# Leaving out the products of zeros that TensorE runs while it waits, in a two-layer MLA and RWKV-7 encoder

## The chip, the cores and the metric

One Trainium2 chip, one of its cores. The time is device microseconds of one execution of the whole program; three executions were timed, and one more was taken with the hardware profiler. TensorE (PE) has a granted clock of two levels, 2.4 GHz (shown as 1.00) and 1.2 GHz (shown as 0.50). The other engines are VectorE (DVE), ScalarE (ACT), GpSimd (POOL) and SyncE (SP), which issues the loads. Where a line number stands with an L, it is the line of the kernel as the profile names it.

## What is computed

`x` is 256 tokens by 1024, float32, and passes two layers:

```
x += 1/2 * SwiGLU_1(rms(x))                       # 1024 -> 2816 -> 1024
p  = rms(x) @ W_in
y_mla  = MLA(p[:, :416])                          # 8 heads, 96 wide keys, 64 wide values, chunk-causal mask
y_rwkv = RWKV7(p[:, 416:])                        # 8 heads of 64, a state carried over the 256 tokens
x += concat(rms(y_mla)*beta_a, rms(y_rwkv)*beta_r) @ W_out
x += 1/2 * SwiGLU_2(rms(x))
```

In MLA the queries and keys come from two small latents, are normed and rotated, and a softmax over masked scores weighs the values. In RWKV-7 each token updates a 64 by 64 state per head with a decay, a rank-one correction and a rank-one addition.

## The kernel before

All products are made of split operands: each float32 weight and activation is held as a rounded high part and the rest (`whi`, `wlo`, `xhi`, `xlo`), and `three` (L1236 to L1239) multiplies high by high, high by low and low by high. Weights stream through a ring of three slots `raw`: SP loads a block, ACT rounds it (L536), DVE subtracts (L719). In the four feed-forward parts TensorE is fed without a break.

Between the two feed-forward parts of a layer stands the mixing stage. Each engine has one order of work written out by hand; engines meet by counted semaphores (`mix_pe`, `mix_dve`, `mix_act`, `mix_pool`, each step with a name), and an engine that waits holds all that is behind it. The parts of the stage that matter here, in TensorE's order, with the times of the first layer in the profiled execution:

- The products with the columns of `W_in`, up to some 276 us. Then sums over the latents (L1397 to L1399, one column each), the gate product (L1404, L1405), a small transpose (`peT`, L1410), and the spreading of the latents' inverse roots over the partitions (`latb`, L1269).
- `kvup` (L1426 to L1428): 12 products of 512 columns. They wait for `lat_lo`, the last of a chain that runs `latb` on TensorE, `lat_n` on DVE (L964), a rounding on ACT (L646) and a subtraction on DVE (L967). Then the bonus sums (`bsum`, L1433, four of 512 columns) and `qup` (L1444 to L1446, 24 of 384 columns). DVE copies the keys out of `kvup`'s banks (L977) once the last of `kvup` is done.
- The Gram matrices `g1` and `g2` of the 16 pairs of chunk and heads (`both`, L1250: two 64 by 64 halves). DVE masks them and forms the start of a triangular inverse (L1000, L1004, L1007), and TensorE waits. Then `ti0`, `ti1`, `tb` and the five levels of the inverse, up to 357 us.
- Attention. 32 transposes of queries and keys (`qkT`), which DVE copies out (L1076); the scores in two halves of four heads (`sc0`, `sc1`, L1520 and L1522); DVE masks and takes maxima, ACT takes exponentials (`ex0`, `ex1`, L680); then per half 12 transposes of the probabilities (`pt0`, `pt1`, L1244), DVE's copies of them (L1105), and 12 products with the values, each run as two (`pv0`, `pv1`, L1540 to L1542). ACT's `ex1` waits for `pt0`, DVE's copy for `pt0` or `pt1`, and `pv` for that copy.
- The scan, four chunks `c`, each a chain that goes back and forth between TensorE and DVE: `x{c}`, DVE's copy (L1147), `u{c}`, DVE's copy (L1151), `s{c}`, DVE's decay (L1162), with the outputs `y{c}` and the first half of `x{c+1}` behind `s{c}` on TensorE.
- The output products, while DVE norms the scan's result (from L1167 on).

In the waits of this order stand calls of `keep_clock(b, n)`: `n` products of a 128 by 512 tile of zeros (bfloat16), into a bank that is free at that time:

```
for _ in range(n):
    mm(bank[b][:], zeros[:, 0:P], zeros[:], start=True, stop=True)
```

There are 2 before `peT`, 5 before `kvup`, 8 before the scores, 14 before `pt0`, 8 before `pv0`, and twice 3 in each of the scan's four chunks: 61 a layer. 12 more stand at the program's start, before TensorE's wait for the constants, while SP's first loads are under way. That is 134 in all. Nothing reads what they write.

Of the kernel before, what the change touches and what calls it, by code (L numbers as in the profile page):

```python
# [34 lines left out]
P = 128  # L35
# [218 lines left out]
def build(nc, x, par, w, consts, out):  # L254
    with ExitStack() as ctx:
        def sb(name, shape, dt=F32):
            return ctx.enter_context(nc.sbuf_tensor(name, shape, dt))
# [4 lines left out]
        bank = [ctx.enter_context(nc.psum_tensor(f"bank{i}", [P, 512], F32)) for i in range(8)]  # L262
# [22 lines left out]
        zeros = sb("zeros", [P, 512], BF16)  # L285
# [946 lines left out]
        def _(pe):  # L1232
            mm = nc.tensor.matmul
# [7 lines left out]
            def turn(out, in_):  # L1241

                n = in_.shape[0]
                return nc.tensor.transpose(out, in_, ident[0:n, 0:n])  # L1244

            def both(out, lhs, rhs, start, stop, **kw):


                for half in (LO, UP):
                    ins = mm(out[half], lhs[half], rhs[half], start=start, stop=stop, **kw)  # L1250
                return ins
# [29 lines left out]
                    ins = spread_rows(bank[b0][:, P * n:P * (n + 1)], n)  # L1281
                ins.then_inc(st.sem, st.step("rb"))

            def keep_clock(b, n):

                for _ in range(n):
                    mm(bank[b][:], zeros[:, 0:P], zeros[:], start=True, stop=True)  # L1287

            def split_ready(b):
                pe.wait_ge(lo_ready, b.number + (RING + 1))  # L1290

# [56 lines left out]
            def mixing(l):  # L1348
                def blk(name):
                    b = mix_block(l, name)  # L1350
                    split_ready(b)
                    return b
# [4 lines left out]
                for i, t in enumerate(tiles):  # L1357
                    b = blk(t)
# [20 lines left out]
                    if t == "g1":  # L1379
                        pe.wait_ge(mix_act.sem, mix_act.at(l, "kksq"))  # L1380
                        heads = con("onesbd")[:, 0:P:64]
                        for j in range(8):
                            ins = mm(bank[4][:, 2 * j:2 * j + 2], sc[:, P * j:P * (j + 1)], heads, start=True,
                                     stop=True)
# [4 lines left out]
                b = blk("pe")  # L1389
# [5 lines left out]
                for t in range(2):  # L1395
                    n = slice(P * t, P * (t + 1))
# [8 lines left out]
                    ins = mm(o, g2b[96:128, P * j:P * (j + 1)], lora[96:128, 2, :], start=False, stop=True)  # L1405
                ins.then_inc(mix_pe.sem, mix_pe.step("gup"))
                pe.wait_ge(mix_act.sem, mix_act.at(l, "pe_T"))
                keep_clock(2, 2)
                for t in range(2):
                    ins = nc.tensor.transpose(bank[2][:, ROPE * t:ROPE * (t + 1)],  # L1410
                                              scaled[96:128, 1, P * t:P * (t + 1)], ident[96:128, 96:128])
# [3 lines left out]
                    ins = spread_rows(bank[3][:, P * j:P * (j + 1)], j)  # L1415
                ins.then_inc(mix_pe.sem, mix_pe.step("latb"))

                keep_clock(0, 5)
                b = blk("kvup")
                pe.wait_ge(mix_dve.sem, mix_dve.at(l, "lat_lo"))  # L1420
                pe.wait_ge(mix_act.sem, mix_act.at(l, "pe"))
                for t in range(2):
                    n = slice(P * t, P * (t + 1))
# [8 lines left out]
                for j in range(2):  # L1432
                    ins = mm(bank[5 + 2 * j][:], con("onesbd"), rT[:, 512 * j:512 * (j + 1)], start=True,  # L1433
                             stop=True)
                ins.then_inc(mix_pe.sem, mix_pe.step("bsum"))
                for hf in range(2):
                    if hf:
                        pe.wait_ge(mix_dve.sem, mix_dve.at(l, "bonus"))
                    b = blk(f"qup{hf}")
                    for t in range(2):  # L1440
                        o, n = bank[4 + 2 * t + hf][:, 0:384], slice(P * t, P * (t + 1))
# [24 lines left out]
                for b in range(2):  # L1466
                    for j in range(8):
# [3 lines left out]
                             start=True, stop=False, skip_group_check=True)  # L1471
# [40 lines left out]
                    ins.then_inc(mix_pe.sem, mix_pe.step(f"qkT{i}"))  # L1512

                pe.wait_ge(mix_dve.sem, mix_dve.at(l, "qkT0"))
                keep_clock(0, 8)
                pe.wait_ge(mix_dve.sem, mix_dve.at(l, "qkT7"))
                for b in range(2):
                    for j in range(4):
                        h = 4 * b + j
                        mm(bank[3 * b][:, P * j:P * (j + 1)], qkT[0][0:QK, h, 0:P], qkT[1][0:QK, h, 0:P],  # L1520
                           start=True, stop=True)
# [1 line left out]
                                 qkT[0][0:QK, h, P:SEQ], qkT[1][0:QK, h, :], start=True, stop=True)  # L1523
                    ins.then_inc(mix_pe.sem, mix_pe.step(f"sc{b}"))
                for b in range(2):
                    keep_clock(6, (14, 0)[b])
                    pe.wait_ge(mix_act.sem, mix_act.at(l, f"ex{b}"))
                    if b:
                        pe.wait_ge(mix_dve.sem, mix_dve.at(l, "pt0"))
                    for m, bk in enumerate(((6, 7, 0), (3, 4, 5))[b]):  # L1530
                        for j in range(4):
                            ins = turn(bank[bk][:, P * j:P * (j + 1)], prob[:, j, P * m:P * (m + 1)])
                    ins.then_inc(mix_pe.sem, mix_pe.step(f"pt{b}"))
                    if b == 0:
                        keep_clock(1, 8)
                    pe.wait_ge(mix_dve.sem, mix_dve.at(l, f"pt{b}"))
                    for j in range(4):
                        h = 4 * b + j
                        s = slice(DV * h, DV * (h + 1))
                        mm(bank[1][:, s], probT[:, 0, P * j:P * (j + 1)], V[:, 0, h, :], start=True, stop=True)  # L1540
                        mm(bank[2][:, s], probT[:, 1, P * j:P * (j + 1)], V[:, 0, h, :], start=True, stop=False)
                        ins = mm(bank[2][:, s], probT[:, 2, P * j:P * (j + 1)], V[:, 1, h, :], start=False,  # L1542
                                 stop=True)
                    ins.then_inc(mix_pe.sem, mix_pe.step(f"pv{b}"))

                pe.wait_ge(mix_act.sem, mix_act.at(l, "tv"))
                for c in range(NC):
                    x_b, u_b, s_b, y_b = bank[4 + c % 2], bank[6 + c % 2], bank[2 + c % 2], bank[c // 2]
                    for h in range(HP):
                        s = slice(64 * h, 64 * (h + 1))  # L1550
                        ins = both(x_b[:, s], M2[:, 4 * c + h, 0, :], v_tok[:, 4 * c + h, :], h == 0, c == 0,
                                   skip_group_check=True)
                    if c:
                        pe.wait_ge(mix_dve.sem, mix_dve.at(l, f"s{c - 1}"))
                        for h in range(HP):
                            ins = both(x_b[:, 64 * h:64 * (h + 1)], AR[:, 4 * c + h, 0, :], rec[:, 2 + c % 2, h, :],
                                       False, True, skip_group_check=True)
                    ins.then_inc(mix_pe.sem, mix_pe.step(f"x{c}"))
                    keep_clock(4 + (c + 1) % 2, 3)
                    pe.wait_ge(mix_dve.sem, mix_dve.at(l, f"x{c}"))  # L1560
                    for h in range(HP):
                        ins = both(u_b[:, 64 * h:64 * (h + 1)], solved[:, 4 * c + h, :], rec[:, 0, h, :], True,
                                   True)
                    ins.then_inc(mix_pe.sem, mix_pe.step(f"u{c}"))
                    keep_clock(4 + (c + 1) % 2, 3)
                    pe.wait_ge(mix_dve.sem, mix_dve.at(l, f"u{c}"))
                    if c < NC - 1:
                        if c == 0:
                            pe.wait_ge(mix_dve.sem, mix_dve.at(l, "o"))
                        for h in range(HP):  # L1570
                            g, o = 4 * c + h, s_b[:, 64 * h:64 * (h + 1)]
                            both(o, k_tok[:, g, :], v_tok[:, g, :], True, False)
                            ins = both(o, b_tok[:, g, :], rec[:, 1, h, :], False, True)
                        ins.then_inc(mix_pe.sem, mix_pe.step(f"s{c}"))
                    if c == 2:
                        pe.wait_ge(mix_dve.sem, mix_dve.at(l, "yg0"))
                    for h in range(HP):
                        g, o = 4 * c + h, y_b[:, 256 * (c % 2) + 64 * h:256 * (c % 2) + 64 * (h + 1)]
                        both(o, v_tok[:, g, :], M2[:, g, 1, :], True, False)
                        ins = both(o, rec[:, 1, h, :], M1[:, g, 1, :], False, c == 0)  # L1580
                        if c:
                            ins = both(o, rec[:, 2 + c % 2, h, :], AR[:, g, 1, :], False, True)
                    ins.then_inc(mix_pe.sem, mix_pe.step(f"y{c}"))
                    if c in (1, 2):
                        pe.wait_ge(mix_dve.sem, mix_dve.at(l, "o" if c == 1 else "ye0"))
                        for f in (2 * c - 2, 2 * c - 1):
                            for t in range(2):
                                ins = turn(bank[2 - c][:, 256 * (f % 2) + P * t:256 * (f % 2) + P * (t + 1)],
                                           ymla[:, t, P * f:P * (f + 1)])
                        ins.then_inc(mix_pe.sem, mix_pe.step(f"yT{c - 1}"))  # L1590
# [20 lines left out]
                for j in range(8):  # L1611
                    ins = mm(bank[6][:, 2 * j:2 * j + 2], ysc[:, P * j:P * (j + 1)], con("meanbd")[:, 0:P:64],
                             start=True, stop=True)
# [10 lines left out]
                for t in range(2):  # L1624
                    for j in range(4):
                        ins = mm(bank[0][:, t:t + 1], ysc[:, SEQ * j + P * t:SEQ * j + P * (t + 1)], one,
                                 start=j == 0, stop=j == 3)
# [9 lines left out]

            pe.sem_inc(w_used, RING)
            pe.wait_ge(once, 1)
            keep_clock(7, 12)  # L1640
            pe.wait_ge(const_in, 16)
            first_gains(0)

            for l in range(DEPTH):
                ffn(l, 0)
                mixing(l)
                ffn(l, 1)
# [26 lines left out]
```

## Time and profile before

| what | value |
|---|---|
| three timed runs | 1262.71, 1263.22, 1263.51 us, median 1263.22 |
| the profiled execution's own time | 1261.26 us |
| its span, first to last instruction | 1259.3 us |
| mean granted clock of TensorE | 0.978 |
| TensorE busy with products | 1193.3 us, 95% of the span |
| VectorE busy | 856.7 us, 68% |
| ScalarE busy | 512.7 us, 41% |

The profiled execution spends 1.96 us outside its span. The profile lists for each stretch the busy time of each engine and the mean granted clock, so a clock of 0.54 over 15 us means that TensorE ran at the lower level for most of it. A product's start is measured; its end is modelled, so the spacing of starts tells more than the duration.

### The profile page before, as it was taken

What the parts mean: (1) busy time and instruction counts of PE and PEld (TensorE: products, weight loads), DVE (VectorE), ACT (ScalarE), POOL (GpSimd) and SP (SyncE); (2) the same over time, 40 slices, a digit from 0 to 9 for tenths busy, and PEclk for the clock granted to TensorE, in tenths of its full rate; (3) what the DMA queues carried; (4) which work ended last, traced back from release to release, by engine and by line L of the source; (5) the groups of instructions that cost most, each with busy time, mean ns of one, the idle gap of its engine ahead of it and who ended that gap; (6) DMA issues with size and microseconds to landing.
All of it is one profiled execution on the core that took longest, in us unless ns stands there. A gap on an engine that the chain in (4) does not pass through costs nothing.

```text
span 1259.3 us, 27079 instructions
## 1 busy us (share of the span) xinstructions
PE 1193.3 (95%) x10736; PEld 1082.3 (86%) x10750; DVE 856.7 (68%) x1480; ACT 512.7 (41%) x767; POOL 21.1 (2%) x22
## 2 busy tenths in 40 slices
PE   7999999997998999999999999999888899999998
PEld 6999998985876789999989999989668677999998
DVE  4666667688675776666676666677868648766666
ACT  4444444632120354444454444455222214444443
POOL 0000000011000000000000000000300000000000
PEclk8999999998999999999999999999799999999999
DMA  6666666531010256666656566665210103666664
GB/s 176 201 185 185 185 190 176 139 105 51 4 35 19 84 160 187 186 184 183 183 152 185 184 186 184 189 163 152 73 38 4 51 2 101 193 185 187 184 183 134
DMA packets 243982, 174.60 MB, mean 139 GB/s; under 512 B 10354, under 2 KB 228620, under 8 KB 243916
## 3 DMA queue, kind: packets, MB, share of 16 engines
q1 hardware_dynamic: 243916, 173.64, 47.3%
q8 instruction: 51, 0.84, 0.3%
q14 instruction: 15, 0.12, 0.0%
HBM read 172.57 MB, written 1.05 MB: 138 GB/s over the span
## 4 chain that ended last, share of the span: by engine, by line
PE 78%; DVE 17%; issue 2%; ACT 2%; DMA 1%; SPq 0%; DVEq 0%; ACTq 0%
PE bank L1237 22%; PE bank L1238 21%; PE bank L1239 21%; PE bank L1250 7%; DVE wlo L719 3%; DVE xlo L748 1%; PE bank L1287 1%; ACT whi L536 1%; DVE work L1076 1%; PE bank L1244 1%; DVE work L946 1%; DVE root L735 1%; PE bank L1274 1%; DVE work L1105 1%; DVE root L736 1%
## 5 line engine op out<-in xcount | busy, mean ns | idle before, releaser
L719 DVE TENSOR_TENSOR wlo<-raw,whi 128x1024 fp32r<-128x1024 f32 x324 | 394.1, 1220 | 238.5 <-ACT whi L536 237.6
L1237 PE MATMUL bank<-xhi,whi 128*128 128x256 f32 x1712 | 487.8, 285 | 9.6 <-DVE xlo L748 5.4
L1238 PE MATMUL bank<-xlo,whi 128*128 128x256 f32 x1712 | 485.1, 283 | 0.0
L1239 PE MATMUL bank<-xhi,wlo 128*128 128x256 f32 x1712 | 484.9, 283 | 0.0
L536 ACT ACTIVATE whi<-raw 128x1024 fp32r<-128x1024 f32 x324 | 339.7, 1052 | 280.9 <-PE bank L1239 249.7
L1237 PEld LDWEIGHTS bank<-xhi,whi 128*128 128x128 f32 x1712 | 328.7, 192 | 16.7 <-issue 7.5
L1238 PEld LDWEIGHTS bank<-xlo,whi 128*128 128x128 f32 x1712 | 328.8, 192 | 3.1
L1239 PEld LDWEIGHTS bank<-xhi,wlo 128*128 128x128 f32 x1712 | 328.8, 192 | 0.0
L1237 PE MATMUL bank<-whi,hhi 128*128 128x512 f32 x352 | 138.7, 394 | 6.5 <-DVE hlo L834 6.5
L1238 PE MATMUL bank<-wlo,hhi 128*128 128x512 f32 x352 | 137.9, 392 | 0.0
L1239 PE MATMUL bank<-whi,hlo 128*128 128x512 f32 x352 | 137.0, 389 | 0.0
L574 ACT ACTIVATE work<-work 128x256 f32<-128x256 f32 x88 | 36.9, 419 | 160.5 <-DVE work L824 160.5
L1237 PEld LDWEIGHTS bank<-whi,hhi 128*128 128x128 f32 x352 | 66.4, 189 | 19.8 <-DVE wlo L719 8.3
L1239 PEld LDWEIGHTS bank<-whi,hlo 128*128 128x128 f32 x352 | 66.1, 188 | 14.4
L1238 PEld LDWEIGHTS bank<-wlo,hhi 128*128 128x128 f32 x352 | 66.4, 189 | 10.5
L1250 PE MATMUL bank<-work 64*64 64x64 f32 (+1 forms) x1600 | 60.6, 227 | 5.7 <-DVE work L1067 3.3
L1250 PEld LDWEIGHTS bank<-work 64*64 64x64 f32 x1600 | 56.5, 135 | 6.5 <-DVE work L1067 3.6
L826 DVE TENSOR_TENSOR work<-bank,R 128x256 f32<-128x256 f32 x88 | 36.4, 414 | 9.8 <-PE bank L1239 9.8
L580 ACT ACTIVATE hhi<-work 128x256 fp32r<-128x256 f32 x88 | 36.7, 417 | 10.0 <-DVE work L831 10.0
L1287 PE MATMUL bank<-zeros 128*128 128x512 bf16 x120 | 36.8, 438 | 3.6 <-issue 2.1
L831 DVE SCALAR_TENSOR_TENSOR work<-work 128x256 f32<-128x256 f32 x88 | 37.4, 425 | 3.6
L828 DVE TENSOR_TENSOR work<-work 128x256 f32<-128x256 f32 x88 | 37.4, 424 | 3.0
(211 smaller groups left out, 1089.6 us busy)
## 6 DMA issues: line engine op xcount, KB each, us to landing
raw<-in_ffn_w_gate_dram SPq DMA_DIRECT2D x88, 512.0 KB, 3.9
raw<-in_ffn_w_up_dram SPq DMA_DIRECT2D x88, 512.0 KB, 3.9
raw<-in_ffn_w_down_dram SPq DMA_DIRECT2D x88, 512.0 KB, 3.6
raw<-in_w_in_dram SPq DMA_DIRECT2D x34, 512.0 KB, 3.9
raw<-in_w_out_dram SPq DMA_DIRECT2D x16, 512.0 KB, 3.8
raw<-in_w_in_dram SPq DMA_DIRECT2D x8, 256.0 KB, 3.3
raw<-in_w_q_up_dram SPq DMA_DIRECT2D x4, 384.0 KB, 3.7
xtok<-in_x_dram SPq DMA_DIRECT2D x4, 256.0 KB, 5.3
```

The lines of the kernel that those rows point to most:

```text
L536: nc.scalar.activation(whi[:, b.slot, 0:width], raw[:, b.slot, 0:width], ACT.Copy).then_inc(hi_ready, 1)
L574: nc.scalar.activation(ft[:, parity, :], gs[:, parity, :], ACT.Tanh, scale=0.5).then_inc(tanh_done, 1)
L580: nc.scalar.activation(hhi[:, parity, :], ft[:, 2 + parity, :], ACT.Copy).then_inc(hhi_done, 1)
L719: V_.tensor_tensor(wlo[:, b.slot, 0:width], raw[:, b.slot, 0:width], whi[:, b.slot, 0:width].bitcast(F32), ALU.subtract).then_inc(lo_ready, 1)
L826: V_.tensor_tensor(h, u[:, 0:SEQ], R[:], ALU.mult).then_inc(h_steps, 1)
L828: V_.tensor_tensor(h, h, gs[:, parity, :], ALU.mult).then_inc(h_steps, 1)
L831: V_.scalar_tensor_tensor(h, t, 1.0, h, ALU.add, ALU.mult).then_inc(h_steps, 1)
L1237: mm(out, hi, mhi, start=start, stop=False, **kw)
L1238: mm(out, hi, mlo, start=False, stop=False, **kw)
L1239: return mm(out, lo, mhi, start=False, stop=stop, **kw)
L1250: ins = mm(out[half], lhs[half], rhs[half], start=start, stop=stop, **kw)
L1287: mm(bank[b][:], zeros[:, 0:P], zeros[:], start=True, stop=True)
```

## The change

All calls of `keep_clock` are removed, and the function with them. Nothing else is moved; the waits stand as they did, and the filling of the tile `zeros` on GpSimd stays.

```diff
-            def keep_clock(b, n):
-
-                for _ in range(n):
-                    mm(bank[b][:], zeros[:, 0:P], zeros[:], start=True, stop=True)
-
...
                 pe.wait_ge(mix_act.sem, mix_act.at(l, "pe_T"))
-                keep_clock(2, 2)
                 for t in range(2):
...
                 ins.then_inc(mix_pe.sem, mix_pe.step("latb"))
 
-                keep_clock(0, 5)
                 b = blk("kvup")
...
                 pe.wait_ge(mix_dve.sem, mix_dve.at(l, "qkT0"))
-                keep_clock(0, 8)
                 pe.wait_ge(mix_dve.sem, mix_dve.at(l, "qkT7"))
...
                 for b in range(2):
-                    keep_clock(6, (14, 0)[b])
                     pe.wait_ge(mix_act.sem, mix_act.at(l, f"ex{b}"))
...
                     ins.then_inc(mix_pe.sem, mix_pe.step(f"pt{b}"))
-                    if b == 0:
-                        keep_clock(1, 8)
                     pe.wait_ge(mix_dve.sem, mix_dve.at(l, f"pt{b}"))
...
                     ins.then_inc(mix_pe.sem, mix_pe.step(f"x{c}"))
-                    keep_clock(4 + (c + 1) % 2, 3)
                     pe.wait_ge(mix_dve.sem, mix_dve.at(l, f"x{c}"))
...
                     ins.then_inc(mix_pe.sem, mix_pe.step(f"u{c}"))
-                    keep_clock(4 + (c + 1) % 2, 3)
                     pe.wait_ge(mix_dve.sem, mix_dve.at(l, f"u{c}"))
...
             pe.wait_ge(once, 1)
-            keep_clock(7, 12)
             pe.wait_ge(const_in, 16)
```

## Rows read from the trace of the kernel before

**Rows 1.** The page: granted clock in 40 slices, then the chain's shares by engine.

```profile
PEclk8999999998999999999999999999799999999999
...
PE 78%; DVE 17%; issue 2%; ACT 2%; DMA 1%; SPq 0%; DVEq 0%; ACTq 0%
```

**Rows 2.** Stretches: length, busy us (instructions) of PE, PEld, DVE, ACT, POOL; clock, DMA.

```profile
278.00:293.00 15.00, 11.49 (x29) 5.42 (x29) 13.68 (x25) 2.39 (x5) 8.85 (x7) 0.54 0.12 35
311.00:314.10 3.10, 0.01 (x1) 0.00 (x0) 3.02 (x3) 0.00 (x0) 0.00 (x0) 0.84 0.00 0
314.10:323.10 9.00, 8.92 (x138) 6.43 (x140) 1.41 (x3) 0.00 (x0) 0.00 (x0) 0.68 0.01 2
932.40:935.50 3.10, 0.00 (x0) 0.00 (x0) 3.04 (x3) 0.00 (x0) 0.00 (x0) 1.00 0.00 0
935.50:941.90 6.40, 6.37 (x140) 4.72 (x141) 1.38 (x2) 0.00 (x0) 0.00 (x0) 1.00 0.01 3
```

**Rows 3.** The same view, ten microseconds of the second layer.

```profile
1000.00:1010.00 10.00, 9.03 (x87) 6.79 (x90) 4.05 (x9) 1.33 (x4) 0.00 (x0) 0.66 0.18 54
```

**Rows 4.** The chain that ended last: start us, us, what; both layers.

```profile
327.75 0.70 DVE work L1067
...
407.97 0.70 DVE work L1167
...
946.51 0.70 DVE work L1067
...
1029.16 0.70 DVE work L1167
```

**Rows 5.** Timeline around `kvup`: start, us, engine, line, operation, idle before and releaser.

```profile
292.69 0.96 DVE L967 TENSOR_TENSOR xlo<-work,xhi 128x768 fp32r<-128x768 f32 x1 [0.91 <-ACT xhi L646]
...
294.06 0.39 PE L1427 MATMUL bank<-whi,xlo 128*128 128x512 f32 x1
...
296.33 0.39 PE L1428 MATMUL bank<-wlo,xhi 128*128 128x512 f32 x1
```

**Rows 6.** Timeline of PE: products of 512 columns in the output stage, first layer.

```profile
434.04 0.63 PE L1238 MATMUL bank<-wlo,xhi 128*128 128x512 f32 x1
434.46 0.63 PE L1239 MATMUL bank<-whi,xlo 128*128 128x512 f32 x1
```

**Rows 7.** Stretches as in rows 2, of the products of zeros alone, without DVE and ACT.

```profile
361.10:363.00 1.90, 1.67 (x7) 0.59 (x6) 0.00 (x0) 1.00 0.00 0
368.20:372.10 3.90, 3.13 (x13) 1.37 (x14) 0.00 (x0) 1.00 0.00 0
373.50:375.60 2.10, 1.89 (x8) 0.72 (x8) 0.00 (x0) 1.00 0.83 256
```

**Rows 8.** Stretches of all instructions: the scores, `pt0`, `pv0`.

```profile
363.00:368.20 5.20, 5.13 (x32) 4.75 (x33) 2.10 (x7) 0.00 (x0) 0.00 (x0) 1.00 0.01 3
372.10:373.50 1.40, 1.32 (x12) 1.33 (x13) 1.40 (x2) 0.02 (x1) 0.00 (x0) 1.00 0.00 0
375.60:378.30 2.70, 2.62 (x24) 2.62 (x24) 0.03 (x1) 1.53 (x8) 0.00 (x0) 1.00 0.50 190
```

**Rows 9.** Timeline of PE: `pv1` in the second layer.

```profile
1002.80 0.63 PE L1540 MATMUL bank<-work 128*128 128x64 f32 x2
1003.22 0.64 PE L1541 MATMUL bank<-work 128*128 128x64 f32 x2
```

**Rows 10.** Timeline of DVE and the weight loads in the scan, first layer.

```profile
393.14 0.42 DVE L1151 COPY work<-bank 128x256 f32<-128x256 f32 x1 [0.78 <-PE bank L1250]
...
393.78 0.20 PEld L1250 LDWEIGHTS bank<-tokens 64*64 64x64 f32 x4 [0.42 <-DVE work L1151]
```

**Rows 11.** PE's timeline at the program's start: the transposes of the input.

```profile
8.77 3.21 PE L1244 MATMUL bank<-cst,xtok 128*128 128x128 f32 x16
```

**Rows 12.** Stretches as in rows 2, of the program's start.

```profile
11.00:12.00 1.00, 0.98 (x5) 0.58 (x3) 0.00 (x0) 0.99 (x2) 0.00 (x0) 0.50 1.17 290
...
13.00:14.00 1.00, 0.00 (x0) 0.00 (x0) 0.81 (x1) 1.00 (x3) 0.00 (x0) 1.00 0.02 4
```

## Prediction

> **What bounds the kernel.** I read the page's chain of waits first: TensorE holds 78% of it, and the slices of the granted clock show the few places where the clock is below full level [rows 1]. All lie in the mixing stages and at the two ends. Then I cut both mixing stages into stretches, because the change acts only there and in the first 10 us. The reader is to see three things in them.
>
> First, what a fall of the clock costs. Both layers have the same wait of 3.1 us without a product before `ti0`. In the first layer the clock fell to 1.2 GHz by the end of it, and the 138 recorded products behind took 9.0 us; in the second it stayed at 2.4 GHz, and 140 took 6.4 us [rows 2]. So a wait of 3.1 us lowers the clock in one layer and not in the other, and this fall cost 2.6 us. The second layer had a fall of its own in the ten microseconds around `pv1` (0.66 on average) [rows 3]; from L1067 to L1167 it took 1029.16 - 946.51 = 82.65 us against 407.97 - 327.75 = 80.22, which is 2.4 us [rows 4].
>
> Second, how slowly the clock comes back. After the fall in the first layer TensorE was busy for all but 0.1 of 9.0 us, and still the mean was 0.68, so some 5.8 us of unbroken products passed at the lower level. From 278 to 293 us TensorE was busy for 11.5 of 15 us and had a mean of 0.54 [rows 2]. Being busy with gaps doesn't by itself bring the clock back.
>
> Third, where the zeros stand. Three runs of them fill nearly all of the 1.9 us ahead of the scores, the 3.9 us ahead of `pt0` and the 2.1 us ahead of `pv0`, at full level [rows 7]. Without them TensorE has nothing to do there.
>
> **The change part by part.** The waits themselves don't become shorter, since DVE and ACT end them. So the sum is what the products behind each wait cost at the lower level, less what the zeros held up. I go through one layer.
>
> *Before `peT`, 2 products:* nothing. The clock is low there anyway, and DVE's root chain for `lat_y2` ends later than `peT`; uncovered, they would be two products at 0.42 us, 0.8 us of gain.
>
> *Before `kvup`, 5 products:* the stretch to 293 us is at the lower level nearly throughout, the five zeros are the last work in it, and `kvup` runs at full spacing: ten starts in 296.33 - 294.06 = 2.27 us, 0.227 each [rows 2, 5]. Products of 512 columns at the lower level start 0.42 apart [rows 6]. `kvup` begins when DVE's L967 is done (292.69 + 0.96 = 293.65), which the zeros don't touch. Without them I expect the clock to be still low: 12 x (0.42 - 0.227) = +2.3 us, all on the path, since DVE's copies wait for the last one. From below: 0, if the clock rises anyway. From above: the 28 products of `bsum` and `qup` too, each some 0.19 more, +5.3. I take 2.3, because `kvup` at that level is 5 us without a break, near the 5.8 after which the clock came back.
>
> *Before the scores, 8 products:* a wait of 1.9 us, shorter than the 3.1 that lowered it once in two, with dense transposes ahead. The scores take 5.13 us [rows 8]; their first half, 2.6, is what DVE's masks wait for; the second half hides behind DVE's maxima of the first. So between 0 and +2.6; I take 0.9, a third.
>
> *Before `pt0`, 14 products:* a wait of 3.9 us, longer than the 3.1, so I expect the clock to fall. `pt0` takes 1.32 us for 12 [rows 8]; transposes at the program's start, mostly at the lower level, took 3.21 us for 16, 0.20 each [rows 11, 12]. So +1.1 to +1.3, say +1.2; DVE's copies and ACT's `ex1` both wait for it.
>
> *Before `pv0`, 8 products:* a wait of 2.1 us right behind. `pv0` is 24 instructions in 2.62 us, 0.109 each [rows 8]; the second layer shows the same form of product at the lower level, two every 0.42 us, 0.21 each [rows 9]. So 24 x 0.10 = +2.4, then `pt1` +1.2 and `pv1` +2.4: +6.0 if the clock stays low. From below 0. I take all of it: between these bursts TensorE waits 2 us twice, `pv` is the kind of work during whose run the clock fell in the second layer [rows 3, 9], and none of the bursts is 5.8 us long.
>
> *In the scan, 24 products:* when it begins at the lower level, `u0` and `s0` pay first; a whole spell in such small products cost 2.6 us [rows 2], so between 0 and 2.6, and I take the middle, 1.3; the dense `s`, `y` and `x` products of the first chunk should then bring the clock back. Against that stands a gain. `s1` started at 393.78, although the copy that it waits for was done at 393.14 + 0.42 = 393.56 [rows 10]: three zeros stood ahead of it. That is 0.2 us; I count six such starts in the first layer, 1.2 us (from below 0).
>
> *At the start, 12 products:* nothing. They end before TensorE's next work, which waits for loads; the transposes of the input begin at 8.77 us [rows 11]. If those run wholly at the lower level, the first few lose some 0.5 us; TensorE then has nothing to do from 12 us on while ACT is fully busy [rows 12], so that covers it. Uncovered it would be +0.5.
>
> Sum of a layer: 2.3 + 0.9 + 1.2 + 6.0 + 1.3 - 1.2 = 10.5 us, 21.0 for both. The second layer has paid for its fall around `pv1` already: -2.4. That leaves +18.6 us. On the profiled execution's own time, 1261.26, it gives 1279.9. The median of the runs shown is 1.96 above that, about one fall; whether such a fall is one that the change replaces or adds to can't be seen, so I set the time between 1279.9 and 1281.8, at **1281 us**, 1.4% slower.
>
> **The rivals.**
>
> *Short spells.* The clock comes back within each dense burst, and each layer pays two spells of the size that the rows show, 2.3 at `kvup` and 2.6 in attention, less 1.2: 2 x 3.7 - 2.4 = +5.0, so 1268 us. For it: one spell cost just 2.4 to 2.6 both times [rows 2, 4]. Against it: here bursts of at most 2.6 us follow waits of 2 to 3.9 us. The Trainium skill (TensorE: Matmul & The Clock Gate, Part 1) says that for modelling the penalty of the ramp is under 1% of a typical kernel's span. By that rule the change would cost less than 12.6 us, below 1276. No run here shows a kernel with many waits in a row.
>
> *The whole scan at the lower level.* The gaps in it are two a chunk. Its 112 pairs of halves are 448 instructions; at full level the second layer's `ti` to `tb` products started some 0.03 us apart [rows 2], so twice that adds 13, 12 more than I count, +24 for both: 1305 us. Against it: the dense part of each chunk.
>
> *The clock stays up.* If the waits, with loads of weights and products around them, don't lower it, only the gain is left: 2 x 1.2 us, 1261 us, 0.2% faster. It decides at the 3.9 us wait before `pt0`: with the clock at 1.00 from there on, 8.5 of my 10.5 us fall away. Against it: 3.1 us sufficed once [rows 2].
>
> *Transposes don't hold the clock.* The scores' first half would run wholly at the lower level, +1.7 a layer, 1284 us. The Trainium skill has this rule (the same page, Part 4): the full clock doesn't engage for transposes, since they don't count as busy in the same way. The trace speaks against it: at the start TensorE ran transposes alone at 0.50, and then the clock was 1.00 [rows 11, 12].
>
> **How the numbers follow.** Forecast 0.65 (its own range 1274 to 1290: the scores at 0 or 2.6, `pv0` to `pv1` between 4 and 6, the scan's start between 0 and 2.6, each twice); short spells 0.17; whole scan 0.08; clock up 0.06; transposes 0.04. The range reaches down to the short spells, 1268, and up by the upper bounds at `kvup` and in the scan, to 1293. A measurement can tell about 0.2% (2.5 us) from no change. Faster 0.03 and same 0.03 are the halves of "clock up"; slower 0.94.
>
> **What would show it.** In the profile after: the clock at 0.50 from the wait before `pt0` to inside the scan; `kvup` at 0.42 spacing; `pv0` and `pv1` some 5 us long each; `s1` starting within 0.1 us of its copy; the feed-forward parts unchanged. The forecast is wrong if `pv0` runs at 1.00, or if `kvup` does.

## The result and the profile after

The changed kernel took 1279.97 us (median of 4 runs, 1276.60 to 1281.09), the kernel before, timed beside it, 1262.97 (4 runs, 1260.77 to 1263.51). The ratio is 1.0134 with an interval of 1.0111 to 1.0156: 17.0 us slower, forecast 18 (1281). The profiled execution took 1280.5 us with a span of 1278.6, 19.3 more than before, at a mean clock of 0.962 against 0.978.

The page of the changed kernel: busy time, the clock in slices, and the chain's shares.

```profile
PE 1176.7 (92%) x10616; PEld 1088.0 (85%) x10616; DVE 857.0 (67%) x1480; ACT 512.4 (40%) x767; POOL 21.1 (2%) x22
PEclk9999999997987999999999999999889789999999
PE 78%; DVE 17%; issue 2%; ACT 2%; DMA 1%; SPq 0%; DVEq 0%; ACTq 0%
```

VectorE and ScalarE are busy as long as before. TensorE has lost its zeros and is less busy, in a span that is longer. The chain's shares are those of [rows 1]; the slices of the two mixing stages show the lower clock. So no engine became a new bound: the same chain runs with slower products in it.

The chain of the changed kernel, where it passes through both mixing stages: start us, us, what.

```profile
329.89 0.70 DVE work L1067
378.03 1.90 DVE work L1105 x3
387.55 1.90 DVE work L1105 x3
394.20 1.42 DVE work L1117 x4
417.63 0.70 DVE work L1167
...
961.09 0.70 DVE work L1067
1008.73 1.81 DVE work L1105 x3
1018.56 1.90 DVE work L1105 x3
1024.80 1.42 DVE work L1117 x4
1048.35 0.70 DVE work L1167
```

From L1067 to L1167 it is 87.74 us in the first layer and 87.26 in the second, where [rows 4] had 80.22 and 82.65. L1105 copies the result of `pt0`, then that of `pt1`. In the chain the two are 9.52 and 9.83 us apart (9.51 and 9.91 by the starts of the copies, of which the chain has the second layer's first group only from 0.08 us on), where an undisturbed layer needs 6.19.

Stretches of the changed kernel: length, then busy us (instructions) of PE, PEld, DVE, ACT, POOL; clock; DMA share; GB/s.

```profile
293.80:298.70 4.90, 4.87 (x13) 3.86 (x14) 3.01 (x6) 0.00 (x0) 0.00 (x0) 0.55 0.52 140
359.70:363.30 3.60, 3.60 (x32) 3.37 (x32) 3.00 (x5) 0.00 (x0) 0.00 (x0) 1.00 0.00 0
363.30:365.30 2.00, 0.02 (x1) 0.01 (x1) 1.87 (x4) 0.00 (x0) 0.00 (x0) 1.00 0.00 0
365.30:370.30 5.00, 4.98 (x20) 4.45 (x21) 0.49 (x3) 0.00 (x0) 0.00 (x0) 0.66 0.00 0
375.90:378.00 2.10, 2.09 (x12) 1.69 (x12) 1.63 (x2) 0.00 (x0) 0.00 (x0) 0.69 0.31 51
380.00:385.10 5.10, 5.10 (x24) 5.10 (x25) 0.00 (x0) 1.42 (x7) 0.00 (x0) 0.50 0.21 80
389.50:393.90 4.40, 4.40 (x24) 4.40 (x24) 1.23 (x2) 0.00 (x0) 0.00 (x0) 0.60 0.39 119
393.90:400.60 6.70, 5.31 (x89) 4.82 (x91) 3.01 (x10) 1.33 (x4) 0.00 (x0) 0.50 0.01 2
400.60:417.60 17.00, 13.47 (x374) 12.04 (x372) 9.18 (x25) 1.06 (x1) 0.00 (x0) 1.00 0.01 2
947.30:956.30 9.00, 9.00 (x134) 6.50 (x135) 1.38 (x2) 0.00 (x0) 0.00 (x0) 0.65 0.01 2
```

The lines follow the first layer. `kvup` runs at 0.55. The 32 transposes ahead of the scores run at 1.00; then come 2.0 us with no work for TensorE, and the first 5.0 us of the scores run at 0.66. `pt0` begins at full level and ends at the lower one (0.69). `pv0` is low throughout: 24 products in 5.10 us, where [rows 8] had 2.62. `pv1` is partly low. The scan is low for 6.7 us and then at 1.00 to its end. The last line is what follows the wait before `ti0` in the second layer, which stayed at 1.00 in [rows 2] and here has its fall too. The change takes nothing out there.

The timeline of PE in the changed kernel shows it product by product: start us, us, line, operation.

```profile
294.82 0.63 PE L1421 MATMUL bank<-wlo,xhi 128*128 128x512 f32 x1
295.25 0.63 PE L1419 MATMUL bank<-whi,xhi 128*128 128x512 f32 x1
...
383.01 0.64 PE L1530 MATMUL bank<-work 128*128 128x64 f32 x2
383.44 0.63 PE L1531 MATMUL bank<-work 128*128 128x64 f32 x2
```

`kvup`'s starts stand 0.43 apart, where [rows 5] had 0.227. The starts of `pv0` are two every 0.43, as in [rows 9].

To see where the 19.3 us lie I cut both layers at the starts of DVE instructions: `kvup` from L937 to the third L992, before `ti0` to the first L1067, levels to L1076, scores to L1089, `pt0` to L1105, `pv0` and `pt1` to the second group of L1105, `pv1` to L1117, scan to L1167, output to the next L748. Durations in us, first / second layer:

| stretch | before | after | longer by | forecast per layer |
|---|---|---|---|---|
| `kvup` | 26.92 / 26.94 | 28.97 / 29.39 | +2.05 / +2.45 | +2.3 |
| before `ti0` | 25.11 / 22.53 | 25.13 / 25.33 | +0.02 / +2.80 | 0 |
| levels | 30.39 / 30.40 | 30.41 / 30.41 | 0 / 0 | 0 |
| scores | 8.52 / 8.52 | 10.09 / 9.84 | +1.57 / +1.32 | +0.9 |
| `pt0` | 7.08 / 7.07 | 7.63 / 7.31 | +0.55 / +0.24 | +1.2 |
| `pv0`, `pt1`, `pv1` | 11.13 / 11.88 | 16.17 / 16.15 | +5.04 / +4.27 | +6.0 |
| scan | 23.10 / 24.77 | 23.42 / 23.55 | +0.32 / -1.22 | +1.3 - 1.2 |
| output | 35.77 / 35.76 | 35.37 / 35.79 | -0.40 / +0.03 | 0 |
| sum | 168.01 / 167.87 | 177.20 / 177.77 | +9.2 / +9.9 | +10.5 / +8.1 |

The second layer's forecast is less by the 2.4 us that its fall around `pv1` had cost already. The sums hold 19.1 of the 19.3 us, so all that lies outside them, the feed-forward parts above all, is unchanged but for 0.2 us.

### The profile page after: what moved, and what is told of

It reads as the page before. It is cut to its first block, busy times and chain, and to the rows that moved or that the text cites. A ratio compares the mean times of both kernels' runs of the same rounds, so it can differ in the third digit from the quotient of the medians.

```text
span 1278.6 us, 26827 instructions
## 1 busy us (share of the span) xinstructions
PE 1176.7 (92%) x10616; PEld 1088.0 (85%) x10616; DVE 857.0 (67%) x1480; ACT 512.4 (40%) x767; POOL 21.1 (2%) x22
## 4 chain that ended last, share of the span: by engine, by line
PE 78%; DVE 17%; issue 2%; ACT 2%; DMA 1%; SPq 0%; DVEq 0%; ACTq 0%
PE bank L1237 21%; PE bank L1238 21%; PE bank L1239 20%; PE bank L1250 8%; DVE wlo L719 3%; DVE xlo L748 1%; PE bank L1244 1%; ACT whi L536 1%; DVE work L1076 1%; DVE work L946 1%; DVE root L735 1%; PE bank L1274 1%; DVE root L736 1%; DVE work L1105 1%; PE bank L1514 1%
## 5 line engine op out<-in xcount | busy, mean ns | idle before, releaser
L1238 PEld LDWEIGHTS bank<-wlo,hhi 128*128 128x128 f32 x352 | 66.4, 189 | 10.5
L660 ACT ACTIVATE work<-bank 128x512 f32<-128x512 f32 x16 | 9.6, 597 | 74.8 <-PE bank L1250 74.8
```

What stands on the lines that cost most here:

```text
L1238: mm(out, hi, mlo, start=False, stop=False, **kw)
```

## The experiments

All start from the kernel before and were timed in three sets, each with its own runs of the kernel before: medians 1262.94 (24 runs), 1262.29 (23) and 1262.26 (15). Products of zeros add nothing to any result, so these kernels compute all that the kernel before does.

### One part alone

**The start.** `e1_no_start` leaves out 12 products at the start and 2 before `peT`.

```
-keep_clock(7, 12)
-keep_clock(2, 2)
```

> Only the 12 products of zeros at the program's start and the 2 before peT are left out. Theory (the zeros matter only where products on the path follow them at a clock that they kept up): no change, 1263 us, within 2.5 us, since ScalarE and VectorE set the end of the first stretch and the clock is low at peT anyway. Rival (every group of zeros carries its share of the 17 us that the whole change costs, 14 of 134 products): +1.8 us, 1264.8.

Measured: 1262.47 us (12 runs), ratio 1.0001 (0.9990 to 1.0012). Nothing, as forecast, to within 1.5 us; the rival's +1.8 is out. What the wait for the loads hides, the zeros can't shorten. In this profile, though, `kvup` of the first layer was partly low (28.52 us, 26.92 before) with its five zeros in place, and so it was once in `e8_best`, which lacks `peT`'s zeros too. `e12_paying` lacks them and had no such fall, so whether they matter to `kvup` isn't settled.

**Before `kvup`.** `e2_no_kvup` leaves out 5 a layer.

```
-keep_clock(0, 5)
```

> Only the 5 products of zeros before kvup are left out. Theory: kvup's 12 products start 0.42 us apart instead of 0.227 in both layers, 2.1 to 2.4 us a layer as in the kernel after, so +4.4 us, 1267.4. Rival (equal shares, 10 of 134 products): +1.3 us, 1264.3.

Measured: 1268.97 us (5 runs, 1267.07 to 1269.12), ratio 1.0038 (1.0018 to 1.0059), which is +4.8 us against an expected 4.4; the rival's +1.3 is out. Stretches of this kernel around `kvup` in both layers, columns as above:

```profile
294.00:300.00 6.00, 5.22 (x12) 4.18 (x13) 3.76 (x7) 0.00 (x0) 0.00 (x0) 0.50 0.43 138
914.00:925.00 11.00, 7.39 (x21) 5.95 (x21) 7.57 (x16) 0.84 (x1) 0.00 (x0) 0.50 0.43 134
```

The clock is at 0.50 to the end of `kvup` in both. The stretch is 29.65 and 29.68 us, 2.7 longer than before.

**The attention's zeros.** `e3_no_attention` leaves out all 30 of a layer.

```
-keep_clock(0, 8)
...
-keep_clock(6, (14, 0)[b])
...
-if b == 0:
-    keep_clock(1, 8)
```

> Only the 30 products of zeros before the scores, before pt0 and before pv0 are left out in each layer; those before kvup, in the scan and at the start stay. Theory: the largest part, as in the kernel after: scores 1.6, pt0 0.3, pv0 to pv1 5 in each layer, less some 2.4 that the second layer of the profiled kernel before pays around pv1 already: +11.5 us, 1274.5. Rival (the loss needs the scan's zeros gone as well, because the scan's zeros bring the clock back at once): half of it, +6 us, 1269.

Measured: 1270.66 us (4 runs, 1267.93 to 1275.65), ratio 1.0075 (1.0049 to 1.0100), +9.5 us. Its interval, 6.2 to 12.6, holds the theory's 11.5 and ends just above the rival's 6, too near for the time to decide. The places do: `pv0` and `pt1` took 9.59 and 9.75 us instead of 6.19, but the scores stayed at full level. Two stretches of this kernel, the scores and `pv0` with `pt1`:

```profile
361.20:366.70 5.50, 5.45 (x32) 4.75 (x32) 2.44 (x6) 0.00 (x0) 0.00 (x0) 1.00 0.00 0
371.00:381.50 10.50, 8.52 (x42) 8.12 (x41) 2.78 (x4) 3.33 (x16) 0.00 (x0) 0.51 0.32 101
```

Behind the same wait of 2.0 us as in the changed kernel the scores are at 1.00 here, in both layers (8.59 us each, against 8.52). In the second stretch TensorE is busy for 8.52 of 10.50 us and stays at 0.51.

**The scores' zeros alone, and the others alone.** `e5_no_scores` leaves out the first line of that diff, `e6_no_pt_pv` the other two.

> Only the 8 products of zeros before the scores are left out in each layer. Theory: this wait of 2 us is shorter than the 3.1 us before ti0, and the 14 and 8 products behind it still stand, so a fall comes in some of the executions only and costs at most the 1.6 us that the kernel after paid here: between 0 and +3 us for both layers, 1264.5. Rival (this wait alone brings the clock down in each layer and the scores lose 1.6): +3.2 us, 1266.2.

> Only the 14 products of zeros before pt0 and the 8 before pv0 are left out in each layer. Theory: the stretch from DVE's first copies of the probabilities to its second ones is 9.5 to 9.8 us instead of 6.2 in both layers, as in the kernel after, with the scores at full level; +5 to 6 us a layer up to the scan's end, less what falls there cost the kernel before: +9 us, 1272. Rival (the attention's loss needs all three groups gone): below half of the +9.5 that leaving out all three cost, +4 us or less, 1267.

`e5_no_scores`: 1268.66 us (4 runs, 1268.02 to 1269.98), ratio 1.0055 (1.0040 to 1.0069), +6.9. The theory falls, since the clock did fall behind a wait of 2 us, in both layers: the scores took 10.07 and 10.10 us, 1.55 and 1.58 more. That is the rival's price for the place, 3.1 in all. The other 3.8 us aren't at the scores but at places that the edit leaves alone: this profile has a fall at `ti0` in both layers (25.12 each) and one around `pv1` and the scan in both (30.50 and 30.49 together). Of the profiled execution before, one layer has the first and the other the second. A stretch of this kernel, the scores:

```profile
364.20:368.60 4.40, 4.40 (x19) 3.85 (x19) 0.17 (x1) 0.00 (x0) 0.00 (x0) 0.61 0.00 0
```

`e6_no_pt_pv`: 1274.92 us (4 runs, 1271.60 to 1277.56), ratio 1.0110 (1.0093 to 1.0126), +13.9. The rival, at most +4, is out; the theory's +9 is too small. Its chain at L1105 in both layers:

```profile
371.75 1.90 DVE work L1105 x3
381.67 1.90 DVE work L1105 x3
...
999.88 1.90 DVE work L1105 x3
1009.80 1.90 DVE work L1105 x3
```

Between `pt0`'s copies and `pt1`'s lie 9.92 us in both layers, against 6.19.

**The scan.** `e4_no_scan` leaves out 24 a layer.

```
-keep_clock(4 + (c + 1) % 2, 3)
...
-keep_clock(4 + (c + 1) % 2, 3)
```

> Only the scan's 24 products of zeros a layer are left out. Theory, as the prediction had it: with the clock at full level when the scan begins, only what they hold up is left, 0.2 us six times a layer: -2.4 us, 1260.6. Rival (the scan's bursts are too thin to hold the clock without them, so that one fall of about 2.5 us in some of the executions takes the gain back): no change, 1263, with the clock lower in the scan.

Measured: 1261.01 us (12 runs, 1260.40 to 1263.03), ratio 0.9988 (0.9978 to 0.9998), -1.5 us. The interval, -2.8 to -0.3, holds the theory's -2.4 and leaves out the rival's 0, but the profile has the rival's fall. Stretches of this kernel: the first chunk of the second layer's scan, then the rest.

```profile
1007.00:1010.00 3.00, 2.15 (x48) 2.02 (x50) 0.69 (x2) 1.31 (x4) 0.00 (x0) 0.81 0.00 0
1010.00:1014.00 4.00, 3.40 (x80) 3.27 (x78) 2.71 (x14) 0.00 (x0) 0.00 (x0) 0.71 0.00 0
1014.00:1028.40 14.40, 11.76 (x326) 10.47 (x320) 7.31 (x15) 1.06 (x1) 0.00 (x0) 1.00 0.01 3
```

Without zeros the clock falls once early in the scan, and this takes back most of what the earlier starts gave: `pv1` and scan together took 27.87 us in this layer, against 28.04 undisturbed with all zeros.

### Two parts together

`e11_no_att_scan` leaves out the attention's and the scan's zeros, `e12_paying` those that seemed to bring nothing (start, `peT` and scan, 62 of 134), by the same deletions as above.

> The zeros of the attention and of the scan are left out (54 a layer); those before kvup, peT and at the start stay. Theory: the whole change costs 17.0 us and leaving out those before kvup alone 4.8, so this is +12.2 us, 1274.8; in each layer 7 to 7.5 us more than undisturbed from the scores to the scan's end, as in the kernel after. Rival (the groups simply add, +9.5 for the attention's and -1.5 for the scan's): +8 us, 1270.5.

> 62 of the 134 products of zeros are left out: those at the start, before peT and in the scan; those before kvup, the scores, pt0 and pv0 stay. Theory: the start and peT give nothing and the scan -1.5, so 1261.3 us. Rival (the scan is safe only with its zeros in some executions): 1263.

`e11_no_att_scan`: 1276.42 us (4 runs, 1275.85 to 1277.96), ratio 1.0109 (1.0089 to 1.0130), +13.8. The expected +12.2 held and the rival's +8 is out. Of the expected 7 to 7.5 us a layer up to the scan's end the first layer has 7.0, the second 9.5. The parts don't add: 9.5 for attention and -1.5 for the scan make 8.0. Stretches of this kernel, `pv0` with `pt1` in the first layer and what lies behind `pv0` in the second:

```profile
373.80:384.10 10.30, 8.06 (x38) 7.54 (x36) 2.38 (x4) 3.32 (x16) 0.00 (x0) 0.50 0.34 102
1001.90:1029.20 27.30, 21.96 (x192) 20.66 (x192) 10.42 (x28) 4.66 (x20) 0.00 (x0) 0.50 0.20 59
```

In the second layer the clock stayed at 0.50 for 27.3 us, far into the scan. Where the attention leaves it low, the scan doesn't surely bring it back.

`e12_paying`: 1262.19 us (11 runs), ratio 0.9995 (0.9984 to 1.0005). Theory (1261.3) and rival (1263) aren't told apart; 62 of the 134 products can go at no cost that these runs resolve.

### Zeros where the clock still fell

The kernel before has falls of its own: at `ti0` and around `pv1`. `e7_add_ti0` puts zeros into the first of these waits.

```
+pe.wait_ge(mix_dve.sem, mix_dve.at(l, "g1_3"))
+keep_clock(3, 12)
 pe.wait_ge(mix_dve.sem, mix_dve.at(l, "p1"))
```

> Nothing is left out; 12 products of zeros are added in the wait of 3.1 us before ti0, where the kernel before has none. Theory (the clock is what the zeros buy): in twelve passes through this place in six profiles the stretch from L992 to L1067 took 22.5 us at full level and 23.9 to 25.4 with a fall, 24.0 on average; with the zeros it takes 22.5 in both layers, so -3 us, 1260. Rival (more work on the bound engine costs time, or does nothing in a wait): 1263 or more.

Measured: 1259.68 us (11 runs, 1258.67 to 1262.31), ratio 0.9979 (0.9970 to 0.9989), -2.6 us against an expected -3. Stretches of this kernel, the wait and the products behind it in the first layer:

```profile
311.00:314.20 3.20, 3.20 (x31) 1.85 (x28) 2.80 (x5) 0.00 (x0) 0.00 (x0) 1.00 0.00 0
314.20:320.60 6.40, 5.92 (x107) 3.78 (x107) 2.36 (x3) 0.00 (x0) 0.00 (x0) 1.00 0.01 3
```

TensorE is busy through the whole wait, the clock is 1.00 behind it, and the stretch is 22.52 and 22.53 us in the two layers.

`e8_best` adds to this the removal of the start's and `peT`'s zeros, two instead of three at each place in the scan, and six in the output stage:

```
 pe.wait_ge(mix_dve.sem, mix_dve.at(l, "gy"))
+keep_clock(6, 6)
 output(4)
```

> The zeros are kept only where they pay: none at the start and before peT, two instead of three in each of the scan's eight waits, 5, 8, 14 and 8 before kvup, the scores, pt0 and pv0 as before, and 12 added before ti0 and 6 in the wait for the first half's normed rows in the output stage. Theory: -3 us at ti0, -1.5 in the scan, -1.5 in the output stage (35.8 us from L1167 to the next norm with a fall there, 35.0 without), so 1257. Rival (each group that goes costs its share, as in the kernel after, and the added ones do nothing): 1265.

Measured: 1259.20 us (12 runs, 1257.21 to 1262.43), ratio 0.9979 (0.9968 to 0.9991), 2 us short of the expected and no faster than `e7_add_ti0`. Its profile has the fall around `pv1` still (`pv1` and scan 27.68 and 29.21 us) and `kvup` low once (28.55). The six zeros in the output stage aren't shown to do anything: that stretch took 35.78 and 34.95 us here and 35.77 twice in the next version, against 35.77 and 35.76 before, and 34.97 and 34.95 in `e3_no_attention`, which has none there. `e9_best_pv1` puts zeros before `pv1` and more of them before `kvup`, `e10_best_latb` fills one more wait besides:

```
-keep_clock(0, 5)
+keep_clock(0, 8)
...
-if b == 0:
-    keep_clock(1, 8)
+keep_clock((1, 6)[b], 8)
```

```
+keep_clock(0, 5)
 pe.wait_ge(mix_dve.sem, mix_dve.at(l, "lat_y2"))
```

> The version before this one (zeros where they pay, 12 more before ti0, 6 in the output stage, two instead of three in the scan), with 8 more before pv1, where TensorE waits 2 us for DVE and every kernel so far has none, and 8 instead of 5 before kvup. Theory: in the profiles so far pv1 and the scan together take 27.6 to 28.0 us undisturbed and up to 30.5 with a fall that begins around pv1; with the zeros they take 27.7 in both layers, -2 us against the version before this one, so 1257 us, 0.4% faster than the kernel before. Rival (the fall only moves on, into the scan): 1259.

> The same with 5 more products of zeros in the wait before latb, which runs at the lower level in every profile so far (2.1 us for 8 products). Theory: if the clock is back before latb it takes 1.05 us, -1 us a layer, 1255; if those five come too late to bring it back, no change against the run beside it, 1257. Rival (they hold latb up, since at the lower level they take 2.1 of the 2.4 us that TensorE waits there): +0.5 us.

`e9_best_pv1`: 1255.77 us (5 runs, 1255.33 to 1255.82), ratio 0.9944 (0.9928 to 0.9961), 1.2 us beyond the expected. Stretches of this kernel over the whole attention and scan, first and second layer:

```profile
300.00:430.00 130.00, 120.22 (x2082) 99.65 (x2081) 89.21 (x175) 31.36 (x66) 0.00 (x0) 1.00 0.08 24
918.00:1047.00 129.00, 119.42 (x2078) 98.94 (x2076) 88.26 (x171) 31.36 (x66) 0.00 (x0) 1.00 0.08 24
```

No fall is left there. `pv1` with the scan takes 27.1 us in both layers, 0.95 below the undisturbed layer of before: that is what two zeros instead of three give back in the scan while the clock stays up. In both layers the eight starts of the scan that wait for a copy of L1147 or L1151 come 0.05 us behind it, so no start is held up any more.

`e10_best_latb`: 1255.12 us (5 runs, 1252.75 to 1255.62), ratio 0.9937 (0.9919 to 0.9955), the lowest median here, though not told apart from `e9_best_pv1`. Its own expectation fell: `latb` took 2.08 us for 8 as in the version without the edit, so the clock is low there either way. The output stretch was 35.00 and 34.95 us against 35.77 in `e9_best_pv1`, whose code there is the same. The clock shows the difference: from 430.1 to 433.6 us it was 0.51 in `e9_best_pv1`, and from 428 to 436 us 1.00 here. Of the five runs of `e10_best_latb` two, at 1252.8 us, had a mean clock of 0.992 and 0.993, the other three 0.986, as all five of `e9_best_pv1`. So the 0.65 us between the medians fit falls in the output stage that come and go; that the edit has a part in them isn't shown.

## Why the prediction was right, and where its sum was not

**The claim that the waits don't shorten and only the products behind them slow down** is right. The chain's shares didn't move, DVE is as busy as before, and the lost time lies where the clock is below full level. Taken out alone, the zeros before `kvup` cost 4.8 us and those of the attention and scan 13.8; the start's cost nothing. 4.8 + 13.8 = 18.6, and the whole change costs 17.0 (the interval of its ratio makes 14 to 19.7). One sign was not as said: the clock was not at 0.50 from the wait before `pt0` on, but fell within `pt0` and came back for a while within `pt1`.

**`kvup`, +2.3 a layer:** right in size and mechanism. The profile after has 2.05 and 2.45 and a spacing of 0.43; `e2_no_kvup` alone has 2.7. (The upper bound, +5.3, was too high: it gives all 28 further products the 0.19 us of a product of 512 columns, and 24 of them have 384 and start 0.17 apart at full level, not 0.227.)

**The scores, +0.9:** too small. The wait of 2 us was held to be short because one of 3.1 us lowered the clock only once in two. Here it lowered it in both layers of the changed kernel, of `e5_no_scores` and of `e11_no_att_scan`, for 1.3 to 1.6 us each, and in neither of `e3_no_attention`. The six are the layers that had a fall at `ti0` before, and the two are those that had none. That the one fall prepares the other is a guess; no run was made for it. A fall at `ti0` also makes the scores start 1.4 to 2.8 us later, so that a matter of timing alone would look the same.

**`pt0`, +1.2:** too large. The clock came back within the scores, at 369.89 us, stayed up over the wait that was to lower it, and fell in the middle of `pt0`, for 0.55 and 0.24.

**`pv0` to `pv1`, +6.0:** right in kind, somewhat too large: 5.04 and 4.27 (5.02 if the second layer is set against an undisturbed 11.13). In the first layer the clock came back for 386.96 to 390.37, within `pt1` and `pv1`. `e6_no_pt_pv` has the full price for `pv0` with `pt1`, 3.73 in both layers. Stretches of the changed kernel, `pv0` to `pt1` and what follows:

```profile
380.00:386.96 6.96, 6.96 (x33) 6.96 (x34) 0.00 (x0) 1.42 (x7) 0.00 (x0) 0.50 0.16 59
386.96:390.37 3.41, 1.43 (x13) 1.19 (x11) 2.83 (x4) 0.00 (x0) 0.00 (x0) 1.00 0.00 0
```

**The scan, +1.3 for a slow start and -1.2 for the starts that zeros hold up:** the sum was near, with +0.32 and -1.22; the second layer's includes the end of the fall that it had paid for. In the changed kernel `s1` started 0.05 us behind its copy, where [rows 10] had 0.22, so a start gains 0.17 us, where the sum had 0.2. The timeline of the changed kernel, VectorE and weight loads:

```profile
403.59 0.42 DVE L1151 COPY work<-bank 128x256 f32<-128x256 f32 x1 [0.79 <-PE bank L1250]
404.06 0.19 PEld L1250 LDWEIGHTS bank<-tokens 64*64 64x64 f32 x4 [0.66 <-DVE work L1151]
```

Six such starts make about 1.0 us a layer, not 1.2. It isn't to be had by leaving the zeros out, as `e4_no_scan` shows; two in place of three give 0.95, all of it.

**The start and `peT`, 0:** right by `e1_no_start`.

**What the sum left out.** Without the wait before `ti0` the two layers of the profiled execution lose 16.3 us, 2.3 less than the 18.6 of the sum. The missing part is made good by the fall at `ti0` in the second layer, 2.80 us, at a place that the change doesn't touch. Whether the clock falls there isn't fixed by the code there: the ten kernels profiled here that leave this place alone have 20 such waits, of which 14 were followed by a fall, and `e7_add_ti0` to `e10_best_latb`, which fill the wait, had none in 8. So a part of the closeness to 1281 is chance; the timed difference, 17.0, is one us below the forecast's 18. The misses of single terms also cancel: the scores cost more than forecast and `pt0` less. And the forecast's own range, 1274 to 1290, doesn't come out of the bounds that it names: from 1281 they make 1272.6 to 1287. The measured time lies in both.

**The rivals.** *Short spells*, 1268 us, is out by the interval (1277 to 1283). The mechanism is half right, though: at the scores the clock did come back within the burst. The Trainium skill's figure for the ramp, under 1% of a typical kernel's span (TensorE: Matmul & The Clock Gate, Part 1), doesn't bound the loss here, which is 1.34% of the time (1.11 to 1.56). *The whole scan at the lower level* didn't happen in the changed kernel (1.00 from 400.6 us), but in `e11_no_att_scan` most of one scan ran so. *The clock stays up* is out. *Transposes don't hold the clock* priced the scores at 2.6 us a layer (the forecast's 0.9 and 1.7 more); the measured 1.57 and 1.32 lie between the two. Its mechanism, that the clock be down when the scores begin, isn't what happened. The timeline of the changed kernel has the 32 transposes ahead of them without a gap, and the stretches behind them follow:

```profile
359.62 3.70 PE L1244 MATMUL bank<-cst,work 128*96 128x128 f32 x32 [0.99 <-DVE work L1061]
...
363.30:366.48 3.18, 1.18 (x8) 1.12 (x8) 1.87 (x4) 0.00 (x0) 0.00 (x0) 1.00 0.00 0
366.48:369.89 3.41, 3.41 (x12) 2.94 (x11) 0.08 (x1) 0.00 (x0) 0.00 (x0) 0.50 0.00 0
```

That is 0.116 each, the clock was 1.00 over them and over the 2.0 us of waiting behind them, and fell only within the scores, 1.2 us after their start. In the ten kernels that keep the zeros in that wait, behind the same transposes, none of the 20 layers had a fall there (8.52 or 8.53 us), although 0.99 us of waiting and 3.70 us of transposes pass without any other product; the 3.1 us of waiting before `ti0` ended in a fall 14 times in 20.

Transposes alone can raise the clock too, and the changed kernel shows it at the program's start, where no zeros run ahead of the 16 transposes of the input. Two rows of PE's timeline there, of two and of three neighbours:

```profile
10.11 0.63 PE L1244 MATMUL bank<-cst,xtok 128*128 128x128 f32 x2
...
11.39 0.55 PE L1244 MATMUL bank<-cst,xtok 128*128 128x128 f32 x3
```

Up to 11.39 us they start 0.21 apart; the last two starts are 0.16 and 0.11 behind the one before. `e10_best_latb` shows the same from 11.48 us on; `e1_no_start`, where the 16 took 3.67 us, does not. So the Trainium skill's rule that the full clock doesn't engage for transposes (TensorE: Matmul & The Clock Gate, Part 4) isn't borne out by this case. The prediction came to that from [rows 11, 12], where zeros ran ahead of the transposes; the argument was weaker than it said, the conclusion holds. Whether they count as much as other products isn't shown.

**What stays open.** `e3_no_attention` leaves out more than `e6_no_pt_pv` and cost less (9.5 us against 13.9). Two places account for most of it in the profiled executions (1268.20 and 1271.60 us): without a fall at `ti0` `e3_no_attention` has 22.53 us twice there, the other 25.12 once; and `pt0` took 8.37 us once in the other. Why they differ there isn't settled, with four runs each that spread over 8 and 6 us. By their intervals, what these sets of zeros are worth is known to 2 or 3 us only.

## What to carry to other kernels

Useless products in TensorE's waits are worth their place where the products behind them are on the critical path: here 17 us of 1263 hang on them. Look for waits that are still empty and followed by a low clock in some executions, fill those, and shorten fills that end behind what they wait for; that took this kernel to 0.994 of its time (`e9_best_pv1`). Judge one profile's falls with care: the same code had its clock fall in one layer and not in the other.

## What the runs showed that was not expected

A wait of 2 us, behind 32 transposes at full level, was enough to bring a fall of the clock in six of eight layers, within the work that followed it. Unbroken work did not always bring it back soon: from 380.00 to 386.96 us, over `pv0` and most of `pt1`, it stayed at 0.50, while in the scores it was back after 3.4 us. Whether the kind of product makes that difference wasn't tried. The spread of times may narrow when such waits are filled: the five runs of `e9_best_pv1` lie within 0.5 us and the 15 of the kernel before beside it within 5.7, but the five of `e10_best_latb` spread over 2.9.

The clock's column can be wrong at the very start. A stretch of `e1_no_start` behind the wait for the first loads:

```profile
16.00:18.00 2.00, 2.00 (x11) 2.00 (x10) 2.00 (x6) 2.00 (x4) 0.00 (x0) 1.00 0.14 34
```

The timeline of PE in the same kernel:

```profile
17.16 0.41 PE L1238 MATMUL bank<-xlo,whi 128*128 128x256 f32 x1
17.37 0.41 PE L1239 MATMUL bank<-xhi,wlo 128*128 128x256 f32 x1
...
19.20 0.28 PE L1238 MATMUL bank<-xlo,whi 128*128 128x256 f32 x1
19.32 0.28 PE L1239 MATMUL bank<-xhi,wlo 128*128 128x256 f32 x1
```

The column says 1.00, and the starts are 0.21 apart; two microseconds on they are 0.12 apart. The spacing of the starts tells the level there, not the column.
